# A hybrid attention and Hyena layer on eight cores: where its sixteen gate units are computed

## The diff under test

The gate units leave the input stage. Their weights are read whole (w_gates), and in attention's last four steps TensorE makes four of them a step as 32-bit products, eight to a unit, into a bank of their own; ScalarE copies each out, GpSimd stores them in pairs, and the tail takes one sigmoid over all. The operand is the sum of the two parts of the core's tokens, stored to memory at the end of the input stage. The two score maps share five banks where they had six, the middle bank half and half, and the projection has two banks where it had one. The filter network's output and w3 are split in the input stage and kept in memory. The first two filter tables are loaded during attention's last steps.

```diff
-OWN_UNITS = [("q", n) for n in range(HEADS)] + [("x2", n) for n in range(CHT)] + [("g", n) for n in range(2 * KD)]
+OWN_UNITS = [("q", n) for n in range(HEADS)] + [("x2", n) for n in range(CHT)]
+OWN_BEFORE = (2, 2, 2, 2, 1, 0)
+GATES = 2 * KD
 IN_START = 2
 
 
 def input_units():
 
     own, out = iter(OWN_UNITS), [("u", n) for n in range(IN_START)]
-    for n in range(IN_START, U_ALL):
-        out += [next(own) for _ in range(4)]
+    for n, some in zip(range(IN_START, U_ALL), OWN_BEFORE):
+        out += [next(own) for _ in range(some)]
         out.append(("u", n))
     return out + list(own)
...
+            sp.wait_ge(prep_sum, 3)
+            sp.dma_start(g.own, own_sum_sb[:]).then_inc(spill, 16)
+            sp.wait_ge(spill, 32)
...
+                if j == NET_AT:
+                    act.wait_ge(prep_in, 16)
+                    act.activation(f_hi[:], f_raw[:], ACT.Copy).then_inc(parts_h, 1)
+                elif j == W3_AT + 1:
+                    act.wait_ge(prep_sum, 2)
+                    act.activation(w3_hi[:], w3_raw[:, 0], ACT.Copy).then_inc(parts_h, 1)
...
+                if j == NET_AT + 1:
+                    dve.wait_ge(parts_h, 1)
+                    dve.tensor_tensor(f_lo[:], f_raw[:], f_hi[:], ALU.subtract).then_inc(parts_l, 1)
+                elif j == W3_AT:
+                    dve.wait_ge(prep_in, 32)
+                    for rows_, op in ((slice(0, HID), ALU.add), (slice(HID, P), ALU.subtract)):
+                        dve.tensor_tensor(w3_raw[rows_, 0], w3_raw[rows_, 0], w3_raw[rows_, 1], op).then_inc(prep_sum, 1)
+                elif j == W3_AT + 2:
+                    dve.wait_ge(parts_h, 2)
+                    dve.tensor_tensor(w3_lo[:], w3_raw[:, 0], w3_hi[:], ALU.subtract).then_inc(parts_l, 1)
+                elif j == OWN_BOTH_AT:
+                    dve.wait_ge(prep_out, 64)
+                    dve.tensor_tensor(own_sum_sb[:], own[:, :, 0, 1:1 + OW], own[:, :, 1, 1:1 + OW], ALU.add
+                                      ).then_inc(prep_sum, 1)
...
-        scores = [st.bank(f"s{m}", 3 * 512) for m in range(2)]
-        turn_bank, proj_bank = st.bank("turn"), st.bank("proj")
+        score_banks = st.bank("s", 5 * 512)
+        scores = [score_banks[:, KEYS * m:KEYS * (m + 1)] for m in range(2)]
+        turn_bank, proj = st.bank("turn"), [st.bank(f"proj{s}") for s in range(2)]
...
         def place_of(i):
 
-            if i < FIRST:
-                return scores[i // 3][:, i % 3 * 512:(i % 3 + 1) * 512]
-            return proj_bank[:]
+            return score_bank(i) if i < FIRST - 1 else proj[i % 2][:]
+
...
+            def gate_weights(n):
+                if n >= GW:
+                    sp.wait_ge(gate_mm, n - GW + 1)
+                sp.dma_start(gw[n % GW][:], g.d["w_gates"][n]).then_inc(gate_in[n % GW], 16)
+
+            sp.wait_ge(k_l, HEADS)
+            sp.dma_start(own[:], g.own).then_inc(gate_in[0], 16)
+            for n in range(GW):
+                if n == GW - 1:
+                    sp.wait_ge(ada_dot, LATER)
+                gate_weights(n)
             sp.wait_ge(chunk_mm, len(CHUNKS))
+            gate_weights(GW)
             sp.dma_start(fs.bias[:], g.d["hy_bias"][:, 0]).then_inc(fs.bias_in, 16)
             for p in range(HT):
                 pair = slice(2 * p, 2 * p + 2)
                 sp.dma_start(fs.decay[:, pair], g.d["decay"][:, pair]).then_inc(fs.decay_in[p], 16)
+                gate_weights(GW + 1 + p)
+            for n in range(GW + 1 + HT, GATES):
+                gate_weights(n)
             sp.wait_ge(nk_out, 16 * HEADS)
             for slot in nv_out:
...
+            pool.wait_ge(chunk_mm, len(CHUNKS))
+            for i, to in enumerate((fs.f_hi[:], fs.f_lo[:], fs.w3_hi[:].rearrange("p o c -> p (o c)"),
+                                    fs.w3_lo[:].rearrange("p o c -> p (o c)"))):
+                pool.dma_start(to, g.parts[i]).then_inc(fs.parts_in, 16)
+            pool.wait_ge(qk[1], ATT_UNITS - 2)
+            for m in range(TAB_EARLY):
+                used = slice(0, HT)
+                pool.dma_start(fs.tab[m][:, :, used], g.d["filt_tab"][m][:, :, used]).then_inc(fs.tab_in[m], 16)
+            for n in range(0, GATES, 2):
+                pool.wait_ge(gated, n + 2)
+                pool.dma_start(g.gates[:, n:n + 2], gate_sb[:, n % 4:n % 4 + 2]).then_inc(gate_out[n // 2 % 2], 16)
+            for s in range(2):
+                pool.wait_ge(gate_out[s], 16 * GATES // 4)
 
...
-                for maps in ((0, 1),) if step_chunks[u] else ((0,), (1,)):
-                    map_scores(u, h, q0, s, maps)
-
-            def map_scores(u, h, q0, s, maps):
-                for m in maps:
-                    if u:
-                        pe.wait_ge(exped[m], u)
-                for at in range(0, KEYS, 512):
-                    n = min(512, KEYS - at)
+                def part(cols):
+
                     for q, k, start, stop in ((g.q_hi, k_hi, True, False), (g.q_hi, k_lo, False, False),
                                               (g.q_lo, k_hi, False, True)):
-                        for m in maps:
+                        for m, at, n in cols:
                             rows = slice(HD * m, HD * m + HD)
                             mm = pe.matmul(scores[m][0:QT, at:at + n], q[rows, h, q0:q0 + QT], k[s][rows, at:at + n],
                                            start=start, stop=stop)
-                            if stop and at + n == KEYS:
-                                mm.then_inc(qk[m], 1)
+                    return mm
+
+
+
+                end, start = ((0, 1024, 256),), ((1, 0, 256),)
+                if step_chunks[u]:
+                    for m in range(2):
+                        if u:
+                            pe.wait_ge(exped[m], u)
+                    part(end).then_inc(mid, 1)
+                    part(((0, 0, 512), (1, 256, 512)))
+                    pe.wait_ge(mid, 2 * u + 1)
+                    part(start).then_inc(mid, 1)
+                    part(((0, 512, 512),)).then_inc(qk[0], 1)
+                    part(((1, 768, 512),)).then_inc(qk[1], 1)
+                    return
+                pe.wait_ge(exped[0], u)
+                part(((0, 0, 512),))
+                part(((0, 512, 512),)).then_inc(qk[0], 1)
+                pe.wait_ge(exped[1], u)
+                part(end).then_inc(mid, 1)
+                part(((1, 256, 512),))
+                pe.wait_ge(mid, 2 * u + 1)
+                part(start).then_inc(mid, 1)
+                part(((1, 768, 512),)).then_inc(qk[1], 1)
 
             def turn(u, r):
...
+            def gate(n):
+
+                if n == 0:
+                    for i in (-2, -1):
+                        chunk_free(pe, len(CHUNKS) + i)
+                else:
+                    pe.wait_ge(gated, n)
+                pe.wait_ge(gate_in[n % GW], 16 * (n // GW + 1) + 16 * (n % GW == 0))
+                for k in range(KD):
+                    mm = pe.matmul(proj[0][:, 0:OW], gw[n % GW][:, k], own[:, k], start=k == 0, stop=k == KD - 1)
+                mm.then_inc(gate_mm, 1)
+
...
+            last, gates = ATT_UNITS - 1, gates_of[STEPS - 1]
             tap_group(2, (0, 1))
             tap_group(2, (2, 3))
-            turn(ATT_UNITS - 1, 0)
+            gate(gates[0])
+            turn(last, 0)
+            gate(gates[1])
+            turn(last, 1)
             tap_group(3, (0, 1))
-            turn(ATT_UNITS - 1, 1)
-            values(ATT_UNITS - 1)
+            values(last)
+            gate(gates[2])
+            turn_back(last)
             tap_group(3, (2, 3))
-            turn_back(ATT_UNITS - 1)
+            gate(gates[3])
 
         @block.scalar
         def _(act):
...
             def exp_map(u, m):
+
                 act.wait_ge(maxed[m], u + 1)
+                if m == 0:
+                    act.wait_ge(maxed[1], u + 1)
...
+            def open_bank(n):
+
+                act.wait_ge(gate_mm, n + 1)
+                if n >= 4 and n % 2 == 0:
+                    act.wait_ge(gate_out[n // 2 % 2], 16 * (n // 4))
+                act.activation(gate_sb[:, n % 4], proj[0][:, 0:OW], ACT.Copy).then_inc(gated, 1)
+
...
-                if u == SPLIT_AT:
-                    dve.wait_ge(fs.w3_in, 16)
-                    for o in range(2):
-                        w3_sums(o)
-                    dve.wait_ge(fs.f_h, 1)
-                    dve.tensor_tensor(fs.f_lo[:], f_net[:], fs.f_hi[:], ALU.subtract).then_inc(fs.low, 1)
-                    for o in range(2):
-                        dve.wait_ge(fs.w3_h, o + 1)
-                        dve.tensor_tensor(fs.w3_lo[:, o], f_w3[:, o], fs.w3_hi[:, o], ALU.subtract).then_inc(fs.low, 1)
...
+        tab = fs.tab + [st.sb(f"tab{s}", [P, 2, KU, P], F32R) for s in range(TAB_EARLY, TAB_SLOTS)]
...
-            for m in range(M):
+            for m in range(TAB_EARLY, M):
...
+            act.wait_ge(gates_in, 16)
+            act.activation(gates[:], gates[:], ACT.Sigmoid).then_inc(opened, 1)
```

(107 more changed lines are left out.)

89 lines of the change are left out of this document (41 added, 48 removed).

## The computation

```python
h = _rmsnorm(x, norm1_g) * (1.0 + scale1) + shift1
proj = h @ w_in
q, k, v, u_hy, gates = jnp.split(proj, SPLITS, axis=-1)      # gates: 2 * 1024 columns
o_attn = _diff_attention(q_att, k_all, v_all, lam, lam_init, attn_subln_g)
o_hy = _hyena(u_hy, conv_w, conv_b, filt_w1, ..., filt_w3, filt_freq, hy_bias)
g_attn, g_hy = jnp.split(jax.nn.sigmoid(gates), 2, axis=-1)
merged = g_attn * (o_attn @ w_br_attn) + g_hy * (o_hy @ w_br_hy)
x = x + gate1 * (merged @ w_out)
```

## Where the time went without the edit

| | us |
|---|---|
| median of 3 runs | 1099.02 |
| the three runs | 1097.39, 1099.02, 1152.33 |
| the profiled execution, its own time | 1090.34 |
| its span on the slowest core | 1088.6 |
| spans of the eight cores | 1074.8 to 1088.6 |
| granted TensorE clock, mean of a core | 0.890 to 0.928 |

### One profiled run, no edit

One profiled execution on the slowest core, in us unless ns is written; L12 is line 12 of the kernel. 1 busy time (PEld: TensorE's weight loads), 2 busy tenths in 40 slices (PEclk: granted clock), 3 DMA queues, 4 the chain that ended last, 5 costly groups with the idle time before them and its releaser, 6 DMA issues. The chain is left out here.

```text
span 1088.6 us, 14086 instructions; the slowest of 8 cores (1074.8 to 1088.6 us)
## 1 busy us (share of the span) xinstructions
PE 923.3 (85%) x5302; PEld 808.2 (74%) x5302; DVE 708.1 (65%) x1107; ACT 398.9 (37%) x665; POOL 93.0 (9%) x124
## 2 busy tenths in 40 slices
PE   3497999998899999999882777699898787699996
PEld 0477988987788878888661556488777787699996
DVE  5996576661556564765558664585766497799662
ACT  5534334441233342423323133321111364566540
POOL 0000100000000000000001043143123000000000
PEclk9876888888989999999767789799989897899998
DMA  8916865656223332323200627798658596377830
GB/s 251 332 51 186 239 210 176 213 195 182 73 73 88 98 92 68 103 69 113 96 1 10 213 91 257 252 285 258 191 186 278 202 317 196 120 247 239 266 118 27
DMA packets 58268, 181.28 MB, mean 167 GB/s; under 512 B 8279, under 2 KB 14137, under 8 KB 57818
## 3 DMA queue, kind: packets, MB, share of 16 engines
q1 hardware_dynamic: 46362, 135.70, 39.0%
q0 software_dynamic: 11840, 44.68, 13.1%
HBM read 157.27 MB, written 18.19 MB: 161 GB/s over the span
## 5 line engine op out<-in xcount | busy, mean ns | idle before, releaser
L2236 DVE TENSOR_TENSOR tl_wlo<-hy_raw,tl_whi 128x1024 fp32r<-128x1024 f32 x84 | 101.1, 1219 | 7.4 <-ACT tl_whi L2184 7.4
L157 DVE TENSOR_TENSOR sequence_wlo<-sequence_raw,sequence_whi 128x1024 fp32r<-128x1024 f32 x52 | 63.1, 1220 | 54.7 <-ACT sequence_whi L152 54.7
L2184 ACT ACTIVATE tl_whi<-hy_raw 128x1024 fp32r<-128x1024 f32 x84 | 87.7, 1052 | 18.9 <-PE tl_b L113 16.6
L152 ACT ACTIVATE sequence_whi<-sequence_raw 128x1024 fp32r<-128x1024 f32 x52 | 54.5, 1056 | 92.9 <-DMA sequence_raw<-in_w_inputs 56.0
L1300 DVE TENSOR_REDUCE at_nmax<-at_s 86x1 f32<-86x1280 f32 x32 | 46.2, 1481 | 52.5 <-PE at_s L1109 52.0
L102 PE MATMUL at_proj<-sequence_whi,sequence_hhi 128*128 128x256 f32 x224 | 67.5, 301 | 13.0 <-DVE at_v L1333 13.0
L103 PE MATMUL at_proj<-sequence_wlo,sequence_hhi 128*128 128x256 f32 x224 | 65.2, 291 | 0.0
L104 PE MATMUL at_proj<-sequence_whi,sequence_hlo 128*128 128x256 f32 x224 | 65.1, 291 | 0.0
L102 PE MATMUL own_u<-sequence_hhi,sequence_whi 128*128 128x512 f32 x128 | 56.7, 443 | 8.5 <-DVE sequence_wlo L157 8.5
L1227 ACT ACTIVATE at_e<-at_s,at_nmax 86x1280 f32<-86x1280 f32 x32 | 42.3, 1322 | 58.9 <-DVE at_nmax L1300 58.9
L103 PE MATMUL own_u<-sequence_hlo,sequence_whi 128*128 128x512 f32 x128 | 56.1, 438 | 0.0
(11 more groups left out here) (315 smaller groups left out, 2412.3 us busy)
## 6 DMA issues: line engine op xcount, KB each, us to landing
hy_raw<-in_w_tail SPq DMA_DIRECT2D x84, 512.0 KB, 4.7
hy_tab<-in_hy_tab POOLq DMA_DIRECT2D x48, 512.0 KB, 5.2
sequence_raw<-in_w_inputs SPq DMA_DIRECT2D x36, 512.0 KB, 7.4
ip_wa<-in_w_adaT SPq DMA_DIRECT2D x19, 512.0 KB, 6.5
sequence_raw<-in_w_kv SPq DMA_DIRECT2D x16, 512.0 KB, 4.4
s_spec<-fi_ob SPq DMA_DIRECT2D x28, 256.0 KB
hy_spec<-s_spec SPq DMA_DIRECT2D x14, 512.0 KB, 6.6
at_wa<-in_w_adaT POOLq DMA_DIRECT2D x13, 512.0 KB, 4.1
```

The source lines that it names most:

```text
L152: act.activation(g.w_hi[:, j % SLOTS], g.ring.place(j)[:], ACT.Copy).then_inc(g.hi_done, 1)
L157: dve.tensor_tensor(g.w_lo[:, j % SLOTS], g.ring.place(j)[:], g.w_hi[:, j % SLOTS], ALU.subtract).then_inc(g.lo_done, 1)
L2184: act.activation(w_hi[j % SLOTS][:], raw[j % RAW][:], ACT.Copy).then_inc(hi_done, 1)
L2236: dve.tensor_tensor(w_lo[j % SLOTS][:], raw[j % RAW][:], w_hi[j % SLOTS][:], ALU.subtract).then_inc(lo_done, 1)
```

## Measured

Run time went down by 2.9%.

| | before | after |
|---|---|---|
| median us | 1098.77 (4 runs) | 1066.84 (4 runs, 1064.77 to 1069.13) |
| ratio, 95% interval | | 0.9714 [0.9688, 0.9740]: faster |
| profiled execution's own time; its span | 1090.34; 1088.6 | 1067.04; 1065.3 |
| spans of the eight cores | 1074.8 to 1088.6 | 1048.1 to 1065.3 |

The forecast was 1062 us; the time lies 5 us above it and inside the range. In some executions the cores of one die run at a lower clock and the kernel takes some per cent longer (1152.33 us of the kernel before is one); ratios and intervals leave those out.

What follows compares the result with a forecast made beforehand. TensorE was taken to set the pace in the input stage and to be half slack in attention's last four steps. The sum was 1099 - 39 + 13 - 8 - 5 + 2 = 1062 us, range 1044 to 1087.

Steps and rivals of the forecast that it cites:

- The gate units' removal, -39 us: Input stage: sixteen gate units at 2.45 us leave a stretch TensorE fills; nearly all 39 us won.
- the loads to keep up: Input stage: loads were expected to keep up, so nearly all of the 39 us is won.
- The gate units' new place, +13 us: Attention's last steps: twelve gate units before the last step add 9 us, or 13 allowing for parts at low clock.
- the early tables, -5 us: Filter stage's start: two tables loaded early win 5 of 21.6 us idle, since VectorE's tail holds the rest.
- the values step: Basis of the gate unit's price: ten 32-bit products of 128 columns in 2.34 us there, so 2.5 us a unit.
- denser work lifts the clock: Attention's last four steps: 40 us busy at clock 0.65 become some 28 at full clock; 58 us replace 49.
- the last four units cost about nothing: Attention's end: the last four gate units go beside VectorE's tail and cost about nothing.
- The rival of the forecast: Last steps stay at 0.65, twelve gates add 46 us, score pieces eat bank's gain: about 1102 us; slower 0.05, within 2% 0.23.
- The banks, -8 us: Attention: second projection bank removes 13.0 us of evacuation waits, score pieces give some back; net -8 us.
- a loss for unpaired score pieces: Attention: scores in five banks run in more, partly unpaired pieces, giving back some of the 13.0 us; net -8.
- The sigmoid at the tail, +2 us: Tail: one sigmoid over all gates adds 2 us.

## Looking back

### Why the prediction was right, and which terms of its sum were not

The main cause of the result, 1098.8 to 1066.8 us (ratio 0.9714), is in two parts, and the larger is the one that looks like an accessory. The new bank layout of attention, put alone into the kernel before, gave a ratio of 0.9827 [0.9798, 0.9856], 19 us. All the rest, chiefly the gate units' move, is the step from 0.9827 to 0.9708 (the kernel after, timed beside it), 13 us. The total of the forecast was right because two of its terms missed in opposite directions; that they nearly cancelled is luck.

**The gate units' removal, -39 us: mis-sized.** The forecast priced sixteen units at the distance of two starts, 2.45 us, and took nearly all of it as won, expecting the loads to keep up. The input stage fell by 22.3 us (241.8 to 219.5, mean of the cores). With the gate units left out, the other units in their new order and nothing else of the change, it fell by 27.8 us. Three things failed.

First, the price. It came from a core whose clock in that stage was 0.81, while six of the eight had 0.96 to 0.99; on those an own unit starts 2.14 us after the one before, so sixteen are 34 us.

Second, TensorE's waits in the stage grew: from 80 us to attention's first product it was idle for 18.5 us before and 32.2 us after (mean of the cores). Some 6 us of that come at the third u unit. On every core of both kernels ScalarE's copy for a coming unit waits there for the weights' DMA, and VectorE, whose order has that unit's lower part ahead of the work that frees the u bank, waits with it. Before, four own units stand ahead of that u unit; on the slowest core TensorE waits 5.3 us among them for VectorE, and the u unit starts at 102.7 us. After, there are two own units, it waits 11.0 us, and the u unit starts at 99.2: two own units fewer won 3.5 us here. So the loads did not keep up, and own units had hidden part of it. After:

```profile
95.20 1.06 ACT L152 ACTIVATE sequence_whi<-sequence_raw 128x1024 fp32r<-128x1024 f32 x1 [4.92 <-DMA sequence_raw<-in_w_inputs]
...
99.17 0.76 PE L102 MATMUL own_u<-sequence_hhi,sequence_whi 128*128 128x512 f32 x1 [11.05 <-DVE ip_folded L795]
```

and before:

```profile
93.63 1.06 ACT L152 ACTIVATE sequence_whi<-sequence_raw 128x1024 fp32r<-128x1024 f32 x1 [4.89 <-DMA sequence_raw<-in_w_inputs]
...
97.85 2.66 PE L111 MATMUL ip_o<-own_x,sequence_whi 128*128 128x348 f32 x8 [3.98 <-DVE ip_q L787]
```

Third, the stage does not end with TensorE: from the last u unit's end to attention's first product took 15.1 us before, with four gate units inside it, and 27.1 us after. The x2 units now stand last, so VectorE's short convolution of them and their store follow the last product; before they had been stored early and only a gate's sigmoid and store came last. The end of the stage in the timeline after, the last product's unit at 212 us, then VectorE, then the stores of x2 and of the gates' operand:

```profile
212.03 1.84 PE L113 MATMUL ip_o<-own_x,sequence_wlo 128*128 128x174 f32 x8
...
219.56 0.40 DVE L821 SCALAR_TENSOR_TENSOR ip_x<-ip_u,own_cw,ip_x 128x172 f32<-128x172 f32 x1
219.99 0.33 SPq L635 DMA_DIRECT2D s_x<-ip_x  x1
220.36 0.44 SPq L637 DMA_DIRECT2D s_own<-ip_ownsum  x1
```

and the same end before, x2 stored at 240 us, the last sigmoid at 248 us, attention's first product at 252.2 us:

```profile
240.08 0.43 SPq L617 DMA_DIRECT2D s_x<-ip_x  x1
...
248.13 0.35 ACT L712 ACTIVATE ip_gates<-ip_gates 128x172 f32<-128x172 f32 x1 [0.17 <-DVE ip_gates L787]
```

VectorE's rotation of q is a smaller part: one unit later, it shortened this end by 3 us and the kernel by nothing that can be measured. The operand's sum and store are not the reason for the longer idle end: the kernel before with its gate units left out has neither, has the x2 units last too, and ends with 11.3 us of idle TensorE. That it is the order of the x2 units that costs the other 6 us (10.8 against 4.8 us) is what remains and what the traces say; another order was not tried.

**The gate units' new place, +13 us, and the early tables, -5 us: right in their sum.** Together +8; the last steps grew by 8.8 us (76.8 to 85.6), of which the bank layout, put alone into the kernel before, makes 2.4 (79.2). A unit of eight 32-bit products took 2.60 us in the trace, 2.44 us to the start of what follows, where 2.5 had been worked out from the values step. VectorE's last work ended at 594.5 us before and the first filter product came at 600.6; after, at 559.5 and 560.2: the tables gave 5.5 us on the slowest core, 4.9 in the mean.

The step that carried the term, that denser work lifts the clock, held: 0.72 to 0.96 over the cores, and the stretch's other products took 33.8 us where they had taken 44.8. (The forecast took 40 us at 0.65 as 28 us at the full clock; they are 26.)

That the last four units cost about nothing did not hold quite: from the last scores to the first filter product the cores took 42.3 us after and 44.2 before, with 4.9 us won by the tables, so by this estimate these units cost some 3 us.

Nor do their products alone make the price. With seven of eight gate products left out, 34 us of them, the last steps were only 4.7 us shorter: 11.9 us went back into the other products, as the clock was 0.74 again, and 14.2 us into idle TensorE. So a gate unit also costs what it waits for, which the forecast did not have; after, on the slowest core, that is its weights:

```profile
PE at_proj L1259 <- DMA at_gw<-in_w_gates: 4.1, 4, 1.8
```

The rival of the forecast, the clock staying at 0.65, the bank's gain eaten by the score pieces and no gain in all (its terms add up to 1103 us, not 1102), did not come. The Trainium skill, "TensorE: Matmul & The Clock Gate", section "Part 1: The HAM clock gate", says that the array's default state is throttled and that activity releases it; these rows agree, 0.74 without the gates' products and 0.96 with them.

**The banks, -8 us: mis-sized by more than half.** The forecast took 13.0 us of waits and subtracted a loss for unpaired score pieces. The thirteen steps that hold the projection's chunks fell by 21.8 us, 20.7 with the banks alone. The score pieces cost nothing there that shows: TensorE is busy for all of 210.4 us. What they may cost is in the last steps, 2.4 us with the banks alone. The waits were more than the 13.0 us for VectorE's evacuations (2.4 us more for ScalarE's), and the work around them was longer as well: before, TensorE was busy for 217.2 us for the products that later took 210.4, at a clock of 0.98 (0.91 in the first 56 us) against 1.00. With the second bank taken from the kernel after, 17.7 us came back in these steps and the ratio was 0.9853 against 0.9708.

Why VectorE held the single bank is in its order of work. In the kernel before it takes the row maxima and rotates a key head before it copies the values' chunk:

```profile
291.41 2.88 DVE L1300 TENSOR_REDUCE at_nmax<-at_s 86x1 f32<-86x1280 f32 x2 [10.78 <-PE at_s L1109]
295.50 1.22 DVE L1360 TENSOR_TENSOR at_kraw<-at_kraw,at_cos 128x1024 f32<-128x1024 f32 x1 [1.20 <-DMA out_new_k<-at_kraw]
...
299.55 0.75 DVE L1333 COPY at_v<-at_proj 128x256 f32<-128x256 f32 x2
```

and TensorE stood still for 3.11 us until 300.45. The engine that empties a bank need not be busy (VectorE 60% here), only late.

**The sigmoid at the tail, +2 us: small, as forecast.** The tail went from 213.6 to 214.9 us, and to 214.0 in the second trace; kernels whose tail was not changed had 212.3 to 213.6.

**Not in the sum: the Hyena stage.** Its code is unchanged, and in the first trace of the kernel after it took 5.7 us more (183.8 to 189.5) at a clock of 0.87 instead of 0.92. In a second trace of the same kernel, from a second set of runs, and in five of other variants, it took 181.5 to 184.4 us, and the kernel's ratio to the one before was the same in both sets (0.9714 and 0.9708). Whoever reads only the first pair of traces puts this down to the change.

### What to carry to other kernels

Price a removal where the stage ends and where its loads are late, not where the engine is full: work that fills TensorE may hide a wait for weights or another engine's chain at the end of the stage (39 us priced, 22 won), and what is moved last sets the new chain. Read the price on more than one core. A bank handed from TensorE to an engine that works in order costs the longest thing in that engine's queue, and a second bank took all of that away (19 us here) for one bank fewer under the scores. Where TensorE waits often, look at the granted clock first: extra products there can cost a fraction of their length, 4.7 us for 34, partly as they lift the clock for their neighbours and partly as they fill idle time.

### What the runs showed of the hardware

- The clock of one stage differs between cores and executions of one kernel. In the input stage of the kernel before cores 0 and 1 were at 0.82 and cores 2 and 3 of the same die at 0.96 and 0.99, and a u unit took 12.8 us on the first and 11.1 us on the others; in the other kernels most cores had 11.1 us there. Core 1 had 0.81 in each of four windows of 25 us running, from 120 to 220 us, with TensorE busy for 98.8 of those 100 us; as a mean, that is neither of the clock's two levels, 1.2 and 2.4 GHz. The Trainium skill, "TensorE: Matmul & The Clock Gate", section "Part 1: The HAM clock gate", names a peak-current limiter that takes a whole die to 13/16 of the clock, which is 0.81; the size agrees, but these traces show it on two cores of a die while the other two are near the full clock (again on cores 4 and 5 of the variant with one of eight gate products, 0.81 and 0.82 beside 0.94 and 0.91). By a u unit's time it costs 15% while it holds.
- With the same products, TensorE's busy time itself shrank when its waits went: 217.2 to 210.4 us in attention's thirteen steps with chunks. Idle time before the engine is not all that a wait costs.
- Attention's thirteen steps with chunks took 210.4 to 211.3 us on every core in the four traces with two projection banks and the gates moved, while the same steps with one bank took 226.8 to 236.3 us in three: here the stretch without waits is also the steadiest.
